# One feed-forward stage, three edits: the order of the conv taps, an earlier first weight block, and waits per tile in the second product

**Profiler page.** One profiled execution on the slowest core, in us unless ns is written; L12 is line 12 of the kernel. 1 busy time (PEld: TensorE's weight loads), 2 busy tenths in 40 slices (PEclk: granted clock), 3 DMA queues, 4 the chain that ended last, 5 costly groups with the idle time before them and its releaser, 6 DMA issues.

```text
span 1378.4 us, 20772 instructions; the slowest of 8 cores (1365.7 to 1378.4 us)
## 1 busy us (share of the span) xinstructions
PE 1013.6 (74%) x6004; PEld 504.4 (37%) x6004; DVE 911.0 (66%) x1425; ACT 658.4 (48%) x1317; POOL 327.4 (24%) x243
## 2 busy tenths in 40 slices
PE   1696678677778742332317896999999999969997
PEld 0353334334434431121101343554444444424443
DVE  2573366587988748878835596688888888833322
ACT  2784313356767844554155354555555555521111
POOL 1411333243330010000002000455545455410000
PEclk9998898888989985555558998899999999989999
DMA  5952211321111203213452164232222332123232
GB/s 161 313 177 87 77 47 33 92 74 33 48 46 63 68 26 49 51 11 61 107 166 65 57 239 180 92 123 106 93 92 92 113 117 92 62 77 122 92 123 92
DMA packets 47119, 131.65 MB, mean 96 GB/s; under 512 B 13832, under 2 KB 18568, under 8 KB 43792
## 3 DMA queue, kind: packets, MB, share of 16 engines
q1 hardware_dynamic: 47008, 130.32, 29.6%
HBM read 107.67 MB, written 20.99 MB: 93 GB/s over the span
## 4 chain that ended last, share of the span: by engine, by line
DVE 36%; PE 35%; issue 13%; DMA 6%; ACT 6%; SPq 2%; DVEq 1%; ACTq 0%; POOL 0%; POOLq 0%
PE psum L769 11%; DVE accg L1365 10%; DVE accv L1365 10%; PE psum L531 5%; PE psum L564 5%; DMA xt<-xw 4%; PE psum L727 3%; DVE mx L1038 2%; PE psum L759 2%; ACT hnb L781 1%; ACT hnT L795 1%; DMA gs<-Zp 1%; ACT pbf L802 1%; DVE xr L1338 1%; PE psum L518 1%
## 5 line engine op out<-in xcount | busy, mean ns | idle before, releaser
L759 PE MATMUL psum<-hn2T,wub 128*128 128x412 bf16 (+1 forms) x1760 | 336.8, 338 | 13.0 <-POOL wub L1435 9.6
L759 PEld LDWEIGHTS psum<-hn2T,wub 128*128 128x128 bf16 x1760 | 160.1, 97 | 189.5 <-issue 82.7
L1365 DVE SCALAR_TENSOR_TENSOR accg<-psum,cw_s,accg 128x410 f32<-128x410 f32 (+1 forms) x220 | 141.8, 645 | 46.5 <-DVE accv L1365 18.1
L531 PE MATMUL psum<-winu,hnT 128*128 128x512 bf16 x512 | 134.9, 411 | 41.1 <-ACT hnT L795 38.2
L769 PE MATMUL psum<-wdb,actT 128*128 128x512 bf16 x704 | 153.9, 382 | 12.8 <-POOL actT L1451 12.8
L1365 DVE SCALAR_TENSOR_TENSOR accv<-psum,cw_s,accv 128x410 f32<-128x410 f32 (+1 forms) x220 | 141.8, 645 | 32.1 <-DVE accg L1365 19.5
L1451 POOL TENSOR_TENSOR actT<-accg,accv 128x410 bf16<-128x410 f32 (+1 forms) x110 | 116.3, 1057 | 169.1 <-DVE accv L1365 161.7
L960 ACT ACTIVATE accg<-accg 128x410 f32<-128x410 f32 (+1 forms) x110 | 60.0, 545 | 146.8 <-DVE accg L1365 146.8
L781 ACT ACTIVATE hnb<-xt 128x1024 bf16<-128x1024 f32 x64 | 68.0, 1063 | 81.6 <-DMA xt<-xw 81.5
L769 PEld LDWEIGHTS psum<-wdb,actT 128*128 128x128 bf16 x704 | 69.2, 98 | 97.3 <-issue 15.6
L795 ACT ACTIVATE hnT<-psum 128x1024 bf16<-128x1024 bf16 x64 | 65.3, 1020 | 73.4 <-PE psum L518 72.9
(11 more groups left out here) (221 smaller groups left out, 1628.4 us busy)
## 6 DMA issues: line engine op xcount, KB each, us to landing
xt<-xw SPq DMA_DIRECT2D x64, 512.0 KB, 4.1
wus<-wup SPq DMA_DIRECT2D x22, 1024.0 KB, 6.6
wds<-wdown SPq DMA_DIRECT2D x22, 512.0 KB, 4.5
xr<-xo SPq DMA_DIRECT2D x16, 512.0 KB, 3.9
hs<-xr SPq DMA_DIRECT2D x16, 512.0 KB, 2.6
hr<-hs SPq DMA_DIRECT2D x16, 512.0 KB, 4.1
out<-ob SPq DMA_DIRECT2D x16, 512.0 KB, 2.9
wst<-win SPq DMA_DIRECT2D x15, 512.0 KB, 8.2
```

The lines of the kernel that those rows point to most:

```text
L531: ins = e.matmul(ps[u_bank(t)], h[:, dc, t % 8, :], winu[:, dc, :], start=(dc == 0), stop=(dc == 7))
L759: ins = e.matmul(ps[(2 * k + gv) % 8][:, 0:n + 2], wub[fc % 2][:, dc, gv * 128:(gv + 1) * 128], hn2T[:, dc, t0:t0 + n + 2], start=(dc == 0 ...
L1365: e.scalar_tensor_tensor(a, ps[(2 * k + gv) % 8][:, 1 - i:n + 1 - i], cw3[:, ch, 1 - i:2 - i], a, ALU.mult, ALU.add).then_inc(*up("tap", ( ...
```

**Timings so far.**

| | before |
|---|---|
| median of the runs | 1383.2 us |
| fastest of these runs | 1381.9 us |
| the profiled execution: its time / its span | 1379.9 / 1378.4 us |
| spans of the 8 cores in it | 1365.7 to 1378.4 us |
| busy in the span: PE, DVE, ACT, POOL | 74%, 66%, 48%, 24% |
| mean granted TensorE clock of the core shown | 0.878 |

**Task.**

```python
def conv_ffn(h, w_up, conv_w, conv_b, w_down):
    up = h @ w_up                      # 1024 -> 2 * 2816
    up = lax.conv_general_dilated(     # three taps along the tokens, one filter per channel
        up, conv_w[:, None, :], window_strides=(1,), padding=[(CONV_WIDTH - 1, 0)],
        dimension_numbers=('NWC', 'WIO', 'NWC'), feature_group_count=2 * D_FF) + conv_b
    gate, val = up[..., :D_FF], up[..., D_FF:]
    return (jax.nn.silu(gate) * val) @ w_down
...
        h = h + mix @ w_out[i]
        h = h + conv_ffn(rms_norm(h, ln2_g[i]), w_up[i], conv_w[i], conv_b[i], w_down[i])
    return rms_norm(h, lnf_g)
```

**Change tried.**

1. Conv taps. DVE takes the four taps of a block in the order gate 1, value 1, gate 2, value 2, in place of gate 1, gate 2, value 1, value 2. The first taps wait for `evac`, the second ones for the first tap of the same half.
2. The first channel block moves up. Its weights have buffers of their own, `wus0` and `wub0`, in a region that stage D doesn't use. SP loads them in the stage before D, ahead of the load of `g2`; POOL casts them ahead of its `PH_D` barrier. PE runs `product_up(0)` between `oproj(16)` and `turn_rows(15)`, and of the barrier `PH_D` it keeps only `gstd`, `res` and `hn2T`.
3. The second product has banks 4 to 7 and no `PH_E` barrier on PE: its first two tiles wait for the taps of blocks 106 to 109 that used the same banks, and the last of the 22 matmuls of a tile waits for the `actT` block that it reads. SP loads `lnf` when the last first-product matmul is done.

```diff
+    top[0] = R_Z + 3 * 3072
+    wus0 = f32("wus0", 8 * 256).rearrange("p (c n) -> p c n", c=8)
+    wub0 = bf("wub0", 8 * 256).rearrange("p (c n) -> p c n", c=8)
...
-        for s in PH_D:
-            e.wait_ge(*end(s))
-
-        for k in range(5 * NFC):
+        def product_up(k):
             fc, c = divmod(k, 5)
             t0, n = UP[c]
             if c == 0:
                 e.wait_ge(*at("wu", fc))
+            wgt = wub[fc % 2] if fc else wub0
             for gv in range(2):
                 if k >= 4:
                     e.wait_ge(*at("tap", (k - 4, gv, 1)))
...
+        for n in range(19):
+            if n < 17:
+                oproj(n)
+            if n == 17:
+
+                e.wait_ge(*at("hn2T", 4))
+                product_up(0)
+            if n >= 2:
+                turn_rows(n - 2)
+        for s in ("gstd", "res", "hn2T"):
             e.wait_ge(*end(s))
+        for k in range(1, 5 * NFC):
+            product_up(k)
 
         for n in range(16):
             for hf in range(2):
-                if n >= 2:
-                    e.wait_ge(*at("fin", (n - 2, hf)))
+                b = 4 + n % 2 * 2 + hf
+
+                e.wait_ge(*at("fin", (n - 2, hf)) if n >= 2 else at("tap", (5 * NFC - 4 + n, hf, 1)))
                 for f in range(NFC):
-                    ins = e.matmul(ps[(n % 2) * 2 + hf], actT[:, f, n * 128:(n + 1) * 128], wdb[:, f, hf * 512:(hf + 1) * 512], start=(f == 0), stop=(f == NFC - 1))
+                    if f == NFC - 1 and hf == 0:
+                        if n == 0:
+                            e.wait_ge(*at("wd", f))
+                        e.wait_ge(*at("act_out", 5 * f + (128 * n + 127) // 410))
+                    ins = e.matmul(ps[b], actT[:, f, n * 128:(n + 1) * 128], wdb[:, f, hf * 512:(hf + 1) * 512], start=(f == 0), stop=(f == NFC - 1))
                 ins.then_inc(*up("down", (n, hf)))
...
-        def taps(k, gv):
+        def tap(k, gv, i):
             fc, c = divmod(k, 5)
             n = UP[c][1]
             ch = fc + gv * NFC
             a = (accg, accv)[gv][k % 3][:, 0:n]
-            e.wait_ge(*at("evac", (k, gv)))
+            e.wait_ge(*at("evac", (k, gv)) if i == 0 else at("tap", (k, gv, 0)))
+            e.scalar_tensor_tensor(a, ps[(2 * k + gv) % 8][:, 1 - i:n + 1 - i], cw3[:, ch, 1 - i:2 - i], a, ALU.mult, ALU.add).then_inc(*up("tap", (k, gv, i)))
+        for k in range(5 * NFC):
             for i in range(2):
-                e.scalar_tensor_tensor(a, ps[(2 * k + gv) % 8][:, 1 - i:n + 1 - i], cw3[:, ch, 1 - i:2 - i], a, ALU.mult, ALU.add).then_inc(*up("tap", (k, gv, i)))
-                e.wait_ge(*at("tap", (k, gv, i)))
-        for k in range(5 * NFC):
-            for gv in range(2):
-                taps(k, gv)
+                for gv in range(2):
+                    tap(k, gv, i)
...
-        for s in PH_D:
-            e.wait_ge(*end(s))
 
         def weight_up(fc):
             e.wait_ge(*at("wu_in", fc))
-            if fc >= 2:
+            if fc >= 3:
                 e.wait_ge(*at("up", (5 * fc - 6, 1)))
-            e.tensor_copy(wub[fc % 2], wus).then_inc(*up("wu", fc))
+            e.tensor_copy(wub[fc % 2] if fc else wub0, wus if fc else wus0).then_inc(*up("wu", fc))
...
         weight_up(0)
+        for s in PH_D:
+            e.wait_ge(*end(s))
         weight_up(1)
...
+        e.dma_start(out=wus0.rearrange("p c n -> p (c n)"), in_=wup_d[0]).then_inc(*up("wu_in", 0, 16))
         e.wait_ge(*at("w_out", 8))
         e.dma_start(out=g2, in_=g2_d).then_inc(*up("g2_in", "all", 16))
...
         for fc in range(NFC):
+            if fc > 1:
+                e.wait_ge(*at("wu", fc - 1))
             if fc:
-                e.wait_ge(*at("wu", fc - 1))
-            e.dma_start(out=wus.rearrange("p c n -> p (c n)"), in_=wup_d[fc]).then_inc(*up("wu_in", fc, 16))
+                e.dma_start(out=wus.rearrange("p c n -> p (c n)"), in_=wup_d[fc]).then_inc(*up("wu_in", fc, 16))
...
-        for s in PH_E:
-            e.wait_ge(*end(s))
+        e.wait_ge(*end("up"))
         e.dma_start(out=lnf, in_=lnf_d).then_inc(*up("lnf_in", "all", 16))
```

More of the change, by code:

```diff
@@ L326, in build_program @@
     wus = f32("wus", 8 * 256).rearrange("p (c n) -> p c n", c=8)
+    top[0] = R_Z + 3 * 3072
+    wus0 = f32("wus0", 8 * 256).rearrange("p (c n) -> p c n", c=8)
+    wub0 = bf("wub0", 8 * 256).rearrange("p (c n) -> p c n", c=8)
+    assert top[0] <= R_Z + 4 * 3072
     assert top[0] <= 53215, top[0]
@@ L741, in pe @@
             e.matmul(ps[2][0:r, 420 + n:421 + n], srow[0:1, t0:t0 + r], ones[0:1], start=True, stop=True).then_inc(*up("gcol", n))
-        for n in range(19):
-            if n < 17:
-                oproj(n)
-            if n >= 2:
-                turn_rows(n - 2)
-        for s in PH_D:
-            e.wait_ge(*end(s))
-        for k in range(5 * NFC):
+        def product_up(k):
             fc, c = divmod(k, 5)
@@ L758, in pe @@
                 for dc in range(8):
-                    ins = e.matmul(ps[(2 * k + gv) % 8][:, 0:n + 2], wub[fc % 2][:, dc, gv * 128:(gv + 1) * 128], hn2T[:, dc, t0:t0 + n + 2], start=(dc == 0), stop=(dc == 7))
+                    ins = e.matmul(ps[(2 * k + gv) % 8][:, 0:n + 2], wgt[:, dc, gv * 128:(gv + 1) * 128], hn2T[:, dc, t0:t0 + n + 2], start=(dc == 0), stop=(dc == 7))
                 ins.then_inc(*up("up", (k, gv)))
-        for s in PH_E:
+        for n in range(19):
[7 more added lines that the diff above has]
+        for s in ("gstd", "res", "hn2T"):
             e.wait_ge(*end(s))
+        for k in range(1, 5 * NFC):
+            product_up(k)
         for n in range(16):
             for hf in range(2):
-                if n >= 2:
-                    e.wait_ge(*at("fin", (n - 2, hf)))
+                b = 4 + n % 2 * 2 + hf
+                e.wait_ge(*at("fin", (n - 2, hf)) if n >= 2 else at("tap", (5 * NFC - 4 + n, hf, 1)))
                 for f in range(NFC):
-                    ins = e.matmul(ps[(n % 2) * 2 + hf], actT[:, f, n * 128:(n + 1) * 128], wdb[:, f, hf * 512:(hf + 1) * 512], start=(f == 0), stop=(f == NFC - 1))
+                    if f == NFC - 1 and hf == 0:
[3 more added lines that the diff above has]
+                    ins = e.matmul(ps[b], actT[:, f, n * 128:(n + 1) * 128], wdb[:, f, hf * 512:(hf + 1) * 512], start=(f == 0), stop=(f == NFC - 1))
                 ins.then_inc(*up("down", (n, hf)))
@@ L1381, in dve @@
                 e.wait_ge(*at("down", (n, hf)))
-                e.tensor_tensor(ob[s][:, cols], ps[s * 2 + hf], hr[s][:, cols], ALU.add).then_inc(*up("fin", (n, hf)))
+                e.tensor_tensor(ob[s][:, cols], ps[4 + s * 2 + hf], hr[s][:, cols], ALU.add).then_inc(*up("fin", (n, hf)))
             e.wait_ge(*at("fin_std", n))
```

**After the run.** Run time went down by 4.2%.

The changed kernel takes 1324.6 us (median of four executions; 1382.6 us before). The ratio is 0.9576, with a 95% interval of 0.9557 to 0.9595: 4.2% faster. The profiled execution took 1322.2 us, its span is 1320.7 us; the core shown is now core 4, before it was core 6.

What follows compares the result with a forecast made beforehand. DVE's taps bound the first product at 3.13 us a block; PE at 2.79 would take over. Along PE: 855.8 + 304.1 + 2.4 = 1162.3, plus 151.6 for the second product; gain 57.0 from 1381.5, say 1325; range 1317 to 1345.

Steps and rivals of the forecast that it cites:

- a base midway between two: Start of the sum: 1381.5 us, midway between the profiled execution's 1379.9 and the runs' median of 1383.2.
- The taps: First product on DVE: neighbouring taps of different halves overlap, 0.57 us a tap, 2.3 a block, under PE's 2.79.
- The first rival: First product: taps don't overlap, DVE stays the bound at 3.00 us a block; gain 37 us, 1345; chance 0.10.
- Product 0 in the pause: Before `turn_rows(15)`: product 0's 2.79 us fit PE's 3.33 us pause with half a microsecond to spare; about 3 us gained.
- The 1 MB load: SP's queue, behind the last `z` loads: costs nothing, or at most 5.3 us if transfers shared the engines evenly.
- The charge of the lower clock: Start of the first product: 15 matmuls at 0.333 instead of 0.172 us, 2.4 us; it can be nothing.
- the signs of being wrong: Taps still 0.75 us apart, clock under 0.95 in the products, PE waiting at channel-block changes, or stage D ending after 856.
- the slower rival: Both products: PE's clock gives way under matmuls without pause; 1453 us at clock 0.78, 1430 by the skill's limiter; chance 0.05.
- some 31 from the pace, and some 13 + 2 from the second hand-over: Split of the 57.0 us gain: first product's pace 31, second hand-over 13, its clock 2, besides 8.5 and 3 earlier.
- the prediction's second rival: First product: the order of taps does nothing, 3.13 us a block; 11.2 + 9.4 + 2 = 23 us gained, 1358; chance 0.05.

Runs made afterwards that it cites:

- The barrier back: The changed kernel with TensorE's barrier ahead of the second product put back; 0.9609 of the kernel before (0.9586 to 0.9633).
- The chained kernel: The changed kernel with the new order of the taps, each tap waiting for the one just before it; 0.9715 of the kernel before (0.9690 to 0.9740).
- the kernel with six chunks: The changed kernel with 6 of the 8 input chunks in the first product; 1269.5 us, from the profiled execution alone.

**Why the prediction was right, and where its terms were off.**

The time, 1325 predicted and 1324.6 measured, came out by the mechanism named: the bound passes from DVE to PE. That the two agree within a microsecond is luck: the prediction took a base midway between two that lie 3.3 us apart, and the executions compared here go from 1322.2 to 1325.3 us. The gain is the better measure, 57.0 us predicted and 57.7 between the two spans. Step by step:

- The taps. Predicted 0.57 us a tap and 2.3 us a block; measured 0.55 and 2.21, with PE at 2.79 above them. That neighbours of different halves start before the one ahead has ended was read from other instructions and holds here.
- The first rival took its rule from the Trainium skill ("VectorE: DVE Perf Modes", "The DRAIN you can't avoid") and left out a sentence: the same section adds that "A next op that is not held starts earlier". The taps fit that sentence: 0.55 us from start to start for 0.64 us of length. The section also says of eight copies that a semaphore after each costs nothing extra; here the trace does not agree, since taps that each wait for the one before are 0.75 us apart.
- Product 0 in the pause: it ran from 849.0, left 0.55 us, and delayed nothing. The pause was at clock 1.00, as read.
- The 1 MB load cost nothing that shows: in the trace after, `z` is issued at 720.76 and cast at 725.04, 4.3 us later; before, at 721.77 and 725.82, 4.1 us later.
- The first product from product 1 to the second product: 305 us, predicted 306.5. The charge of the lower clock was 2.4 us in the sum; 14 matmuls in the 3.73 us from 856.27 to 860 instead of 21 at full pace, 7 x 0.174 = 1.2 us.
- One of the signs of being wrong did appear: stage D ends at 856.13 on the core shown, later than 856. It is no delay by the change: over the eight cores `hn2T` ends between 846.4 and 856.1 us, 851.2 on average, and before between 844.4 and 855.7, 851.0 on average.
- The clock: from 900 to 1310 the granted clock is 1.00 on all eight cores of the profiled execution, through both products, and the slower rival did not come there. The peak-current limiter of "TensorE: Matmul & The Clock Gate" in the Trainium skill, part 1, does not show in this trace either.

What was mis-sized is the split of the gain, in the line "some 31 from the pace, and some 13 + 2 from the second hand-over". The total is one path along PE and does not depend on the split; but read as what each edit is worth, the split is wrong. The waits per tile are worth some 4.5 us (the barrier back: 4.4 in the trace, 4.6 by the ratios), and the order of the taps 38 (alone) or 34 (taken back: 0.9823 against 0.9576). Most of the idle time ahead of the second product was DVE's backlog, and the tap order alone brings it from 12.77 to 4.3 us. The charge of the lower clock was a microsecond too high. With the old taps the same two hand-overs bring 24.5 us, which the prediction's second rival had at 23; that sum was right for the kernel without the new pace, and only there.

That rival's reason was also off. It read the 0.17 us gap as the price of two waits in sequence. The chained kernel has two waits before its first taps and a gap of 0.10: the wait that is met early costs 0.07 us behind the blocking one, and nothing ahead of it.

What stays open: the first run of the kernel with product 0 behind the barrier was some 4 us slower than its trace explains in the feed-forward; a second run did not repeat it. Why the clock falls on six cores of the changed kernel and not on the other two is not shown.

**What to carry to other kernels.**

Before an engine's busy time is called its bound, look at the distance of its starts: a chain of instructions that depend on each other pays the full length and a wait each time (0.75 us for a tap), and two such chains taken in turn paid neither here (0.55 us). When a bound passes to another engine, the idle time behind the old one shrinks by itself, so price each wait again in the new schedule and don't add up gains read from the old one. Once the matmuls are the bound, a late start of theirs shows in the time (a first block 10.5 us later cost 11.2 us in the trace), and work that needs only early tiles can fill the pauses ahead of it.

**What the runs showed of the hardware that was not expected.**

- A wait that is already met costs DVE 0.07 us if it stands behind a wait that blocks (0.82 us from tap to tap) and nothing if it stands ahead of it (0.75 us in the chained kernel).
- With half products in the pauses of the last two `turn_rows`, PE's granted clock stays at 1.00 through the hand-over on all eight cores, in both runs. In the changed kernel, with 0.55, 1.27 and 1.27 us of idle time there, it falls on six of the eight (the core shown has 0.63 from 856 to 860), and stays at 1.00 on cores 0 and 6, whose pauses are the same within 0.01 us. Before, with nothing for PE to do until 864, it is 0.50 from 856 to 869.
- DVE can go at 2.21 us a block. Where the kernel with six chunks falls short of that, POOL waits for the load of the next weights (31.5 us in 180); the accumulators that POOL frees then come late too (ACT waits 29.0 us for POOL's products there). So the next bound seems to be the path of the weights, load and cast, at 1.5 MB for each five blocks.
